# Modulation loads of 512 KB on the sync engine's queue, and GpSimd on whole tiles with the masks first

### What is the reference?

```python
c_act = jax.nn.silu(c)
mod = c_act @ w_ada[l] + b_ada[l]
sh1, sc1, g1, sh2, sc2, g2 = jnp.split(mod, N_MOD, axis=-1)
h = modulate(rms_norm(x, norm1_w[l]), sh1, sc1)
...
lower = jnp.where(strict, jnp.einsum("bhncd,bhnsd->bhncs", k_beta, k) * decay, 0.0)
t_inv = lax.linalg.triangular_solve(eye + lower, jnp.broadcast_to(eye, lower.shape),
                                    left_side=True, lower=True, unit_diagonal=True)
...
shf, scf = jnp.split(c_act @ w_ada_f + b_ada_f, 2, axis=-1)
```

### Which lines change?

The modulation weights are loaded whole (1024 x 128, 512 KB) by the sync engine, at fixed places between the weight loads, into two buffers of 8 row blocks in turn. Before, GpSimd issued the loads itself in halves of 256 KB. GpSimd multiplies and adds whole tiles: 4 instructions of up to 128x1024 a tile where it had 7 on halves, and its first modulation tile of a head comes after the second mask. To make room, three buffers of 2 KB go: qk_t is written in place over dec, the squares of q go to th, which adds a wait for the gated z, and the squares of o go to dia. In the last head VectorE waits for the squares of q before the short convolution.

```diff
--- before.py
+++ after.py
@@ -340,14 +340,14 @@
         og_lo = sb("og_lo", [P, H, T], F32R, at=end - 49152)
         sc_out = sb("sc_out", [P, KD, T], at=end - 32768)
         ga_t = sb("ga_t", [P, KD, T], at=end - 16384)
-        names = ["q_s", "k_s", "v_s", "z_g", "th", "cc", "dec", "low_d", "low", "qk_t", "q_g", "u_t", "x_t",
-                 "y_t", "k_beg", "k_dec", "v_b", "q_sq", "dia"]
+        names = ["q_s", "k_s", "v_s", "z_g", "th", "cc", "dec", "low_d", "low", "q_g", "u_t", "x_t",
+                 "y_t", "k_beg", "k_dec", "v_b", "dia"]
         gd = {n: sb("gd_" + n, [P, T], at=work + 2048 * j) for j, n in enumerate(names)}
-        gd["cx"] = gd["th"]
+        gd["qk_t"], gd["cx"] = gd["dec"], gd["th"]
         low_part = (gd["low_d"], gd["dia"])
-        ada_w = sb("ada_w", [P, 2, KD // 2, P], at=work + 2048 * len(names))
-        ada_s = sb("ada_s", [P, 6, P], at=work + 2048 * len(names) + 4096)
-        assert work + 2048 * len(names) + 4096 + 3072 <= end - 65536
+        ada_w = sb("ada_w", [P, 2, KD, P], at=work + 2048 * len(names))
+        ada_s = sb("ada_s", [P, 6, P], at=work + 2048 * len(names) + 8192)
+        assert work + 2048 * len(names) + 8192 + 3072 <= end - 65536
 
         sc_hi = sb("sc_hi", [P, KD, T], F32R, at=work)
         sc_lo = sb("sc_lo", [P, KD, T], F32R, at=work + 16384)
@@ -497,6 +497,11 @@
 
             return ROPE_SETUP + 3 * n
 
+        def ada_tile(h, j):
+
+            return w_ada[:, :, bass.ds(h * (4 * P) + (2 * D + j * P), P)] if j < 4 else \
+                w_ada_f[:, :, bass.ds(h * (2 * P) + (j - 4) * P, P)]
+
         block = ctx.enter_context(nc.Block())
 
 
@@ -527,14 +532,61 @@
             sp.wait_ge(x_even, KD // 2)
             sp.wait_ge(x_odd, KD // 2)
             sp.dma_start(x_kept, x[:]).then_inc(x_saved, 16)
-            with sp.Fori(0, H - 1) as i:
-
-                for t, c in enumerate((SCC0, Q0 + P, K0 + P, V0 + P, SCX0, SCB0, GA0, Z0 + P)):
-                    load(HEAD.tile(t, i), cols(w_in, i * P + c))
-            for t, c in enumerate((SCC0, SCX0, SCB0, GA0)):
-                load(LAST.tile(t, 0), cols(w_in, (H - 1) * P + c))
-            for m in range(KD):
-                load(LAST.tile(4 + m, 0), cols(w_in, GB0 + m * P))
+
+            def head_tile(t, i):
+
+                c = (SCC0, Q0 + P, K0 + P, V0 + P, SCX0, SCB0, GA0, Z0 + P)[t]
+                load(HEAD.tile(t, i), cols(w_in, i * P + c))
+
+            def last_tile(t):
+
+                first = (SCC0, SCX0, SCB0, GA0)
+                load(LAST.tile(t, 0), cols(w_in, (H - 1) * P + first[t] if t < 4 else GB0 + (t - 4) * P))
+
+            def ada_load(h, j, i, done):
+
+                sp.wait_ge(ada_own, 24 * i + 4 * done + 5)
+                sp.dma_start(ada_w[:, j % 2], ada_tile(h, j)).then_inc(ada_land[j % 2], 16)
+
+            for t in range(2):
+                head_tile(t, 0)
+            sp.wait_ge(ab_dve, AB_LINKS)
+            for j in range(2):
+                sp.dma_start(ada_w[:, j], ada_tile(0, j)).then_inc(ada_land[j], 16)
+            for t in range(2, 6):
+                head_tile(t, 0)
+            with sp.Fori(0, H - 2) as i:
+
+                head_tile(6, i)
+                head_tile(7, i)
+                ada_load(i, 2, i, 0)
+                ada_load(i, 3, i, 1)
+                head_tile(0, i + 1)
+                ada_load(i, 4, i, 2)
+                head_tile(1, i + 1)
+                ada_load(i, 5, i, 3)
+                ada_load(i + 1, 0, i, 4)
+                head_tile(2, i + 1)
+                ada_load(i + 1, 1, i, 5)
+                for t in (3, 4, 5):
+                    head_tile(t, i + 1)
+            h = H - 2
+            head_tile(6, h)
+            head_tile(7, h)
+            ada_load(h, 2, h, 0)
+            ada_load(h, 3, h, 1)
+            last_tile(0)
+            ada_load(h, 4, h, 2)
+            last_tile(1)
+            ada_load(h, 5, h, 3)
+            ada_load(h + 1, 0, h, 4)
+            last_tile(2)
+            ada_load(h + 1, 1, h, 5)
+            h = H - 1
+            for t in range(3, 12):
+                last_tile(t)
+                if t >= 7 and t < 11:
+                    ada_load(h, t - 5, h, t - 7)
             with sp.Fori(0, 2) as i:
                 for m in range(4):
                     load(GATE.tile(2 * m, i), cols(w_sc, (i + 1) * (4 * P) + (m - 4) * P))
@@ -627,15 +679,8 @@
 
             factor(N_MIX)
 
-            def ada_load(h, j, half):
-
-                ks = slice(4 * half, 4 * half + 4)
-                src = w_ada[:, ks, bass.ds(h * (4 * P) + (2 * D + j * P), P)] if j < 4 else \
-                    w_ada_f[:, ks, bass.ds(h * (2 * P) + (j - 4) * P, P)]
-                nc.gpsimd.dma_start(ada_w[:, half], src).then_inc(ada_land[half], 16)
-
-            def head(h, more):
-                own = [42 * h + 1]
+            def head(h):
+                own = [24 * h + 1]
 
                 def add(dst, a, b, op=ADD):
 
@@ -643,26 +688,17 @@
                     own[0] += 1
                     pool.wait_ge(ada_own, own[0])
 
-                def modulation(j, half):
-
-                    w = ada_w[:, half]
-                    pool.wait_ge(ada_land[half], 96 * h + 16 * (j + 1))
-                    add(w, w, cact[:, 1, 4 * half:4 * half + 4].unsqueeze(2).to_broadcast([P, 4, P]), MULT)
+                def modulation(j):
+
+                    w = ada_w[:, j % 2]
+                    pool.wait_ge(ada_land[j % 2], 48 * h + 16 * (j // 2 + 1))
+                    add(w, w, cact[:, 1, :].unsqueeze(2).to_broadcast([P, KD, P]), MULT)
+                    add(w[:, 0:4], w[:, 0:4], w[:, 4:8])
                     add(w[:, 0:2], w[:, 0:2], w[:, 2:4])
-                    add(w[:, 0] if half else ada_s[:, j], w[:, 0], w[:, 1])
-                    if half:
-                        add(ada_s[:, j], ada_s[:, j], w[:, 0])
-                    if j < 5:
-                        ada_load(h, j + 1, half)
-                    elif more:
-                        ada_load(h + 1, 0, half)
-
-
-                modulation(0, 0)
+                    add(ada_s[:, j], w[:, 0], w[:, 1])
 
                 pool.wait_ge(g_dve, step(DVE_STEPS, "kss", h))
                 nc.gpsimd.tensor_tensor(col4(S_KN), col4(S_KSS), minus_half, ALU.pow).then_inc(g_pool, 1)
-                modulation(0, 1)
 
                 pool.wait_ge(g_pe, heads(PE_STEPS, h))
 
@@ -674,26 +710,21 @@
                     nc.gpsimd.tensor_tensor(chunks(low_part[n % 2][:]), chunks(gd["low"][:]), every(masks[:, n]), MULT)\
                       .then_inc(g_pool, 1)
                     if n >= 1:
-                        modulation((n + 1) // 2, (n + 1) % 2)
-                for n in range(LEVELS + 1, 12):
-                    modulation(n // 2, n % 2)
+                        modulation(n - 1)
+                modulation(LEVELS - 1)
                 pool.sem_inc(g_pool, 1)
 
                 pool.wait_ge(g_dve, step(DVE_STEPS, "o_mean", h))
                 nc.gpsimd.tensor_tensor(col4(S_ON), col4(S_OMS), minus_half, ALU.pow).then_inc(g_pool, 1)
 
                 pool.wait_ge(g_pe, step(PE_STEPS, "ada_turns", h))
-
 
             pool.wait_ge(masks_in, 16)
             pool.wait_ge(ab_dve, AB_LINKS)
             pool.sem_inc(g_pool, 1)
             pool.sem_inc(ada_own, 1)
-            for half in range(2):
-                ada_load(0, 0, half)
-            with pool.Fori(0, H - 1) as h:
-                head(h, True)
-            head(H - 1, False)
+            with pool.Fori(0, H) as h:
+                head(h)
 
             for half in range(2):
 
@@ -937,8 +968,9 @@
                 nc.scalar.activation(gd["x_t"][:], bank(4), ACT.Copy).then_inc(g_act, 1)
 
                 after_pe("q_tokens")
+                act.wait_ge(cv_dve, 10 * h + 10)
                 for n in range(NC):
-                    q_sq = nc.scalar.activation(part(gd["q_sq"], n), part(bank(7), n), ACT.Square, scale=(P * EPS) ** 0.5,
+                    q_sq = nc.scalar.activation(part(gd["th"], n), part(bank(7), n), ACT.Square, scale=(P * EPS) ** 0.5,
                                                 accum_out=small[:, S_QSQ + n:S_QSQ + n + 1])
                 q_sq.then_inc(g_act, 1)
                 for n in range(LEVELS):
@@ -979,7 +1011,7 @@
 
                 for n in range(NC):
                     after_pe(f"o{n}")
-                    nc.scalar.activation(part(gd["q_sq"], n), part(bank(O_BANK[n]), n), ACT.Square,
+                    nc.scalar.activation(part(gd["dia"], n), part(bank(O_BANK[n]), n), ACT.Square,
                                          accum_out=small[:, S_OSQ + n:S_OSQ + n + 1]).then_inc(g_act, 1)
                 if more:
 
@@ -1571,6 +1603,7 @@
                     if more and n == 4:
                         ahead(3)
                     if not more and n == 0:
+                        after_act("q_squares")
                         short_conv()
                     if not more and n == 1:
                         short_gate()
```

### What did one profiled run look like?

The page is one execution under the profiler, slowest core; times in us unless marked ns, Lnnn a source line. Parts: engine busy times, 40 slices in busy tenths (PEclk is TensorE's granted clock), DMA queues, the critical chain, the costliest instruction groups (busy, mean ns, idle before and its releaser), DMA issues.

```text
span 2240.6 us, 30921 instructions
## 1 busy us (share of the span) xinstructions
PE 2170.1 (97%) x10664; PEld 1788.9 (80%) x10664; DVE 1329.0 (59%) x1870; ACT 861.5 (38%) x1360; POOL 544.4 (24%) x571
## 2 busy tenths in 40 slices
PE   5899999999999999999999999999899999999998
PEld 4788888888888878888888888888777777888886
DVE  6767766676735454344456656544688867565531
ACT  3332333233323223232224555432466645545322
POOL 0478777877760030000110000012000000000011
PEclk8999999999999999999999999999999999999999
DMA  7333333333333323333332333333211123333332
GB/s 281 95 109 103 94 102 99 103 103 102 99 99 104 122 76 106 101 94 92 93 96 78 111 96 94 96 92 93 66 56 49 53 78 93 94 94 101 89 97 71
DMA packets 352577, 216.97 MB, mean 97 GB/s; under 512 B 8648, under 2 KB 342914, under 8 KB 350979
## 3 DMA queue, kind: packets, MB, share of 16 engines
q1 hardware_dynamic: 344019, 188.47, 28.7%
q0 software_dynamic: 7968, 27.27, 4.1%
q10 hardware_dynamic: 528, 0.40, 0.1%
HBM read 211.92 MB, written 4.19 MB: 96 GB/s over the span
## 4 chain that ended last, share of the span: by engine, by line
PE 81%; DVE 9%; issue 4%; POOL 2%; ACT 2%; DMA 1%; SPq 1%; DVEq 0%; POOLq 0%; ACTq 0%
PE ps L2057 23%; PE ps L2059 23%; PE ps L2058 23%; PE ps L2230 5%; PE ps L2084 2%; DVE w_lo L1218 2%; POOL ada_w L642 1%; DMA ada<-w_ada 1%; DVE a_t_lo L1950 1%; ACT at_swap L1121 1%; DVE gd_u_t L1515 1%; DVE a_sb L1974 1%; DMA raw<-w_in 0%; PE ps L2526 0%; DVE small L1941 0%
## 5 line engine op out<-in xcount | busy, mean ns | idle before, releaser
L2057 PE MATMUL ps<-h_hi,w_hi 128*128 128x512 f32 x1896 | 769.3, 406 | 10.5 <-DVE h_lo L1282 5.5
L2059 PE MATMUL ps<-h_hi,w_lo 128*128 128x512 f32 x1896 | 742.5, 392 | 0.0
L2058 PE MATMUL ps<-h_lo,w_hi 128*128 128x512 f32 x1896 | 741.5, 391 | 0.0
L1218 DVE TENSOR_TENSOR w_lo<-raw,w_hi 128x1024 fp32r<-128x1024 f32 x336 | 449.2, 1338 | 364.7 <-ACT w_hi L735 364.2
L735 ACT ACTIVATE w_hi<-raw 128x1024 fp32r<-128x1024 f32 x336 | 355.4, 1058 | 629.3 <-PE ps L2059 594.7
L2057 PEld LDWEIGHTS ps<-h_hi,w_hi 128*128 128x128 f32 x1896 | 358.6, 189 | 82.2 <-issue 14.2
L2059 PEld LDWEIGHTS ps<-h_hi,w_lo 128*128 128x128 f32 x1896 | 357.4, 188 | 77.9
L2058 PEld LDWEIGHTS ps<-h_lo,w_hi 128*128 128x128 f32 x1896 | 358.9, 189 | 64.8
L2057 PE MATMUL ps<-act_hi,w_hi 128*128 128x512 f32 x528 | 208.6, 395 | 0.0
L2059 PE MATMUL ps<-act_hi,w_lo 128*128 128x512 f32 x528 | 207.0, 392 | 0.0
L2058 PE MATMUL ps<-act_lo,w_hi 128*128 128x512 f32 x528 | 204.9, 388 | 0.0
(11 more groups left out here) (358 smaller groups left out, 2863.0 us busy)
## 6 DMA issues: line engine op xcount, KB each, us to landing
raw<-ffn_w_up SPq DMA_DIRECT2D x88, 512.0 KB, 3.8
raw<-w_in SPq DMA_DIRECT2D x72, 512.0 KB, 3.8
raw<-w_ffn_in SPq DMA_DIRECT2D x44, 512.0 KB, 3.8
ada_w<-w_ada POOLq DMA_DIRECT2D x64, 256.0 KB, 3.4
raw<-ffn_w_down SPq DMA_DIRECT2D x32, 512.0 KB, 3.7
raw<-diff_w_qkv SPq DMA_DIRECT2D x24, 512.0 KB, 3.7
ada<-w_ada SPq DMA_DIRECT2D x8, 1024.0 KB, 13.2
ada_w<-w_ada_f POOLq DMA_DIRECT2D x32, 256.0 KB, 3.3
```

The lines of the kernel that those rows point to most:

```text
L1218: nc.vector.tensor_tensor(w_lo[:, tile.slot], raw[:, tile.raw], w_hi[:, tile.slot].bitcast(F32), SUB)\
L2057: nc.tensor.matmul(dst, w_hi[:, tile.slot, k], hi, start=first, stop=False)
L2058: nc.tensor.matmul(dst, w_hi[:, tile.slot, k], lo, start=False, stop=False)
L2059: return nc.tensor.matmul(dst, w_lo[:, tile.slot, k], hi, start=False, stop=last)
```

### What were the times without the change?

| | before |
|---|---|
| time, median of 3 runs (lowest to highest) | 2242.24 us (2239.04 to 2243.74) |
| profiled execution: its time, its span | 2242.73 us, 2240.6 us |
| TensorE matmul busy | 2170.1 us (97%) |
| TensorE weight load busy | 1788.9 us (80%) |
| VectorE busy | 1329.0 us (59%) |
| ScalarE busy | 861.5 us (38%) |
| GpSimd busy | 544.4 us (24%), 571 instructions |
| hardware queue q1 (sync engine): data moved | 188.47 MB |
| software queue q0 (GpSimd): data moved | 27.27 MB |

### Faster or slower?

Run time went up by 1.7%.

The change made the kernel slower: 2278.15 us (2277.45 to 2280.04, 4 runs) against 2240.64 us of the kernel before (4 runs), a ratio of 1.0172 with a 95% interval of 1.0149 to 1.0196. The profiled execution took 2277.45 us with a span of 2275.6 us, 35.0 us more than before. From 900 us on, TensorE is idle for about 25 us in both (1340.00 - 1314.74 us before, 1375.00 - 1350.16 us after). The loss lies in the heads. Once a head GpSimd makes a small instruction for the norm of k, called k_norm here; from that of the first head to that of the eighth it took 507.3 us before and 538.0 us after, which is 30.7 of the 35.0 us. The experiments are compared with later runs of the kernel before (2238.68 us in 25 runs, of which one that took 4393 us is left out of the ratios, and 2240.06 us in 7 runs).

The account below looks back on a forecast made before the run. The prediction took TensorE to bound the kernel in the delta-rule heads. It summed 2.9 us of waits for GpSimd's chain and 1.3 us from VectorE to 4.2 us: 2242.2 - 4.2 = 2238 us, range 2231 to 2244.

Parts of the forecast that it names:

- TensorE is the bound, and the idle time to win is some 8 us in all: In the delta-rule heads TensorE is busy 76.95 us of a 78 us stretch; eight heads offer some 8 us of idle time.
- GpSimd gets quieter and its chain ends ten or more microseconds earlier: In each head, fewer GpSimd instructions (24 instead of 42) and no load issues end its chain ten or more microseconds earlier.
- TensorE's wait for its sums, 2.9 us: TensorE's weight load waited for GpSimd's chain 2.9 us in total, 6 times; this wait was to go.
- the 89.7 us of idle time that the prediction put down to GpSimd's issues: On GpSimd, 64 load issues took 51.1 us with 89.7 us idle ahead of them; these were to move to the sync engine.
- The sync engine has time, and each modulation load falls in a place where GpSimd should be done with the buffer: In the weights' queue, the sync engine's 594.2 us of slot waits leave time, and GpSimd should be done with each overwritten buffer.
- The way to the other side that was named, weights late behind modulation loads, 2250 us: Weights land late behind 512 KB loads, TensorE loses about 1 us a head: 2250 us; slower by over 0.2% had chance 0.13.
- The new waits for the squares were met long before: The waits that the new squares take on were said to be met long before; no time was put down for them.
- The sum, 4.2 us gained from a kernel with nothing late: Whole kernel: 2.9 us of TensorE's wait for GpSimd's chain plus 1.3 us from VectorE give 4.2 us.
- The 1.3 us for VectorE: If GpSimd's traffic slows VectorE, a quieter GpSimd gives back part of TensorE's waits for u (2.3 us) and y (2.6 us): 1.3 us.

### Why was the prediction wrong?

**The main cause.** The kernel became 1.72% slower (1.49 to 1.96%), because one mask in each head but the last is made late: on GpSimd it stands behind a modulation tile whose load the sync engine issues late. The sync engine issues in order: modulation load 2 comes behind weight tile 7, whose load waits for VectorE to free a weight slot. It went out 9.4 us after its own buffer was free. GpSimd works in order too: it waited about 7 us in each head for that load (58.8 us in nine waits, eight of them of about 7 us), with the fifth mask of the triangular inverse behind it, and TensorE waited for the mask, 25.6 us in seven visible waits. With only the fifth mask moved ahead of that wait, and the loads as late as ever, the kernel took 2241.6 us instead of 2278.2 us; with only the two loads moved ahead of the weight tile, 2241.3 us. Each takes back 36.5 us or more of 37.5 us. Both kernels still have the loss in the first head (TensorE waits some 7 us more there) and, with the two loads moved, heads that are 1.3 us shorter than before the change; the two about cancel.

**TensorE is the bound, and the idle time to win is some 8 us in all: right.** The stretch had 76.95 of 78 us busy. What was missed is the other side of it: a kernel whose bound engine is that full pays in full for each new wait. The head went from 72.3 to 76.8 us.

**GpSimd gets quieter and its chain ends ten or more microseconds earlier: right in direction, too large, and worth little.** It is busy 424.7 us instead of 544.4 us, and TensorE's wait for its sums, 2.9 us, is gone. But the last sum of a head ended 57.1 us after k_norm instead of 62.1 us, and 53.7 us after it with the two loads ahead of the weight tile: 5 and 8 us earlier. Of the 89.7 us of idle time that the prediction put down to GpSimd's issues, 49.1 us were one wait at the start, for VectorE's decay column.

**"The sync engine has time, and each modulation load falls in a place where GpSimd should be done with the buffer": this is the step that failed.** GpSimd was indeed done with the buffer, but long before the load's turn came. The prediction looked at one direction, whether the queue would be held up by GpSimd, and that was nearly so (64.3 us of waits, and no more waiting for weights in the heads than before). It didn't look at the other, whether GpSimd would be held up by the queue. The 594.2 us that the sync engine waited for slots were taken as spare time. They were the delay that a load inherits if it stands behind such a wait, here 9.4 us. For a load the question is when its turn comes, not whether its issuer is idle.

**The way to the other side that was named, weights late behind modulation loads, 2250 us: wrong in the main, with a small true part.** In the heads ScalarE waited once for a weight, 6.0 us against 5.8 us before. At the first head it holds: two weight tiles stood behind two modulation loads and their wait for VectorE's beta and decay columns, ScalarE waited 7.1 us for one of them, and TensorE waited 10.6 us instead of 3.4 us for what ScalarE made next.

**The new waits for the squares were met long before: right.** The trace has no idle time of ScalarE ahead of the squares of q.

**The sum, 4.2 us gained from a kernel with nothing late: near in size, and in part by luck.** With all the late places in the sync engine's order moved, the kernel took 2232.2 us against 2238.7 us, ratio 0.9975 (0.9962 to 0.9988), so 3 to 9 us faster. A head there takes 71.1 us instead of 72.3 us. The 2.9 us of waits for the sums are gone. The 1.3 us for VectorE are not shown: the waits for u and y that it was to shorten are still 2.3 and 3.9 us, after 2.3 and 2.6 us before the change. Of the 1.2 us that a head gains, about half is idle time of TensorE (0.7 us a head instead of 1.2 us). The rest is a shorter busy time by the profile (70.4 us a head instead of 71.1 us), which is in no term of the sum and whose cause stays open.

**The clock made each wait dearer.** TensorE's clock was at 1.00 in the 78 us before the change and at 0.96 after. In one head TensorE stood still for 3.6 us and then had a mean of 0.66 for 4.8 us, so in part the 1.2 GHz level; eight small matmuls took 2.07 us there and 1.05 us ahead of it. The Trainium skill, "TensorE: Matmul & The Clock Gate", section "What's actually happening", says that the throttled state is the default and that activity releases it. The trace agrees: 0.66 after the idle, 1.00 before it. With the loads moved the head takes 71.0 us instead of 76.8 us. Of these 5.7 us the wait itself is 3.7 us (25.6 us over seven); of the other 2.0 us, 1.6 us are seen in one head in the matmuls right after it: eight small and three large ones took 3.15 us there (437.22 to 440.37 us), and 1.58 us ahead of the wait (427.99 to 429.57 us).

### What carries over to other kernels?

In a queue that works in order, a load is issued when everything ahead of it has been, so its time is read from the wait of its predecessor, and never from the idle time of the queue. When a load moves to another engine's queue, write down for each one when its buffer comes free, when its turn comes, when it lands and when its reader asks for it; and look at what stands behind the reader. If a side job must wait, put the work that the critical engine needs ahead of that wait: one reordered mask gave back 36.5 us without a load being moved.

### What was not expected of the hardware?

VectorE can be held up by more than one instruction of GpSimd. In a kernel with the changed GpSimd program, but with GpSimd issuing the 512 KB loads itself (2271.9 us), w_lo, VectorE's subtraction for the low part of a weight tile, started at 422.54 us and took 4.64 us instead of 1.2 us; GpSimd ran a mask and a product back to back, without a wait between, until 426.08 us, and w_lo ended 1.1 us later, about its own length. gd_q_s, another VectorE instruction with both inputs in SBUF, took 3.08 us there instead of 0.68 us. Once the product had to wait for the mask it took 1.25 us: it ended 0.6 us after the mask, about its own length, while the product began. A copy from PSUM to SBUF kept its 0.68 us all the time. The Trainium skill, "SBUF — State Buffer", section "Who interferes with whom", says that an instruction of VectorE with two SBUF inputs contends with one of GpSimd that reads SBUF, and that the contention is an exclusive lock. The traces agree: 4.64 and 3.08 us for the two with SBUF inputs, 0.68 us for the copy. In these traces the block spans two GpSimd instructions in a row, and w_lo is recorded as started 0.4 us ahead of the mask that held it up.
